# Feed-forward: a half's additions ahead of its last weight split, and the first up weights loaded during the second norm

## What was changed

Four edits go together. In `ffn_order` the additions for token tiles 0 to 6 come before the last `down` step of a half, and only that of tile 7 after it. The first three up weights get their own slots and parts, in memory that is free once the last product of the second output projection has ended, and their loads wait for that product alone. ACT rounds the first two of them between the roundings of `h3T`, after tiles 1 and 3. Their two low parts are formed on POOL (GpSimd) instead of DVE.

```diff
+FIRST_RING, FIRST_PARTS = 24576, 27648
@@ act_second_out
     for j in range(DT):
         act_cut_turned(m, act, "h3", j, m.h3T, m.col("norm2", j))
+        if j in (1, 3):
+            act_ffn_weight(m, act, j // 2)
@@
+def ffn_slot(m, n):
+    return m.ffn_first[n] if n < 3 else m.ffn_slots[n % 3]
+def ffn_cut(m, n):
+    return m.ffn_first_w[n] if n < 2 else m.ffn_w[n % 2]
+def ffn_low(m, n):
+    return m.at("ffn_first_low" if n < 2 else "ffn_w_low", n)
@@ sp_ffn
-    sp.wait_ge(*at("h3_turned", DT - 1))
+    sp.wait_ge(*at("second_mm", TT - 1, 1))
     for n in range(FFN_LOADS):
+        if n == 3:
+            sp.wait_ge(*at("h3_turned", DT - 1))
         if n >= 3:
-            sp.wait_ge(*at("ffn_w_low", n - 3))
+            sp.wait_ge(*ffn_low(m, n - 3))
...
@@ ffn_order
         for half in range(2):
-            for kk in range(FGROUP // 2):
+            for kk in range(FGROUP // 2 - 1):
                 down(g, half, kk)
-            for t in range(TT):
+
+            for t in range(TT - 1):
                 added(g, half, t)
+            down(g, half, FGROUP // 2 - 1)
+            added(g, half, TT - 1)
@@ act_ffn, dve_ffn
-    for n in range(2):
-        act_ffn_weight(m, act, n)
...
-    for n in range(2):
-        dve_ffn_weight(m, dve, n)
@@
 def pool_ffn(m, pool):
+    for n in range(2):
+        pool.wait_ge(*m.at("ffn_w_high", n))
+        pool.e.tensor_tensor(ffn_cut(m, n).low, ffn_slot(m, n), ffn_cut(m, n).high.bitcast(F32), ALU.subtract
+                             ).then_inc(*pool.done("ffn_first_low", n))
```

More of the change, by code:

```diff
@@ L82 @@
                   "lru_conv", "lru_decay_square", "lru_input", "lru_first", "lru_added", "lru_both", "peak", "share", "fold"),
-    "pool_steps": ("key_c_raw", "qk_high", "v_high"),
+    "pool_steps": ("key_c_raw", "qk_high", "v_high", "ffn_first_low"),
     "dve_start": ("rows_cleared", "vectors", "mix_scale", "low_bound", "score_cleared", "spatial", "gain_rows",
@@ L398, in second @@
         self.actT = self.split_tiles("actT", ACTT, FGROUP, T)
+        self.ffn_first = [self.view(FIRST_RING + 1024 * i, 1024) for i in range(3)]
+        self.ffn_first_w = [self.split(f"ffn_first_w{i}", FIRST_PARTS + 2048 * i, 1024) for i in range(2)]
         self.conv = [self.view(at, T) for at in CONV]
@@ L2510, in ffn_weight @@
     return feature_tile(down[k * P:(k + 2) * P, :], half * BANK, BANK), 2
+def ffn_slot(m, n):
[4 more added lines that the diff above has]
+    return m.at("ffn_first_low" if n < 2 else "ffn_w_low", n)
 def sp_ffn(m, sp):
     at = m.at
-    sp.wait_ge(*at("h3_turned", DT - 1))
+    sp.wait_ge(*at("second_mm", TT - 1, 1))
     for n in range(FFN_LOADS):
+        if n == 3:
+            sp.wait_ge(*at("h3_turned", DT - 1))
         if n >= 3:
-            sp.wait_ge(*at("ffn_w_low", n - 3))
+            sp.wait_ge(*ffn_low(m, n - 3))
         src, k = ffn_weight(m, n)
-        sp.e.dma_start(tiled(m.ffn_slots[n % 3], k), src).then_inc(*sp.landing(f"ffn_in_{n % 3}", n))
+        sp.e.dma_start(tiled(ffn_slot(m, n), k), src).then_inc(*sp.landing(f"ffn_in_{n % 3}", n))
     sp.wait_ge(*at("ffn_mm", FFN_LOADS - FGROUP - 1))
@@ L2553, in up @@
         pair = 2 * (used % 4)
-        w = m.ffn_w[at_w % 2].rearrange("p (k n) -> p k n", k=DT)
+        w = ffn_cut(m, at_w).rearrange("p (k n) -> p k n", k=DT)
         pe.claim(pair, 2)
-        pe.wait_ge(*at("ffn_w_low", at_w))
+        pe.wait_ge(*ffn_low(m, at_w))
         pe.wait_ge(*at("h3_low", DT - 1))
@@ L2565, in down @@
         at_w = 3 * FGROUP * g + 2 * FGROUP + half * FGROUP // 2 + kk
-        w = m.ffn_w[at_w % 2].rearrange("p (k n) -> p k n", k=2)
-        pe.wait_ge(*at("ffn_w_low", at_w))
+        w = ffn_cut(m, at_w).rearrange("p (k n) -> p k n", k=2)
+        pe.wait_ge(*ffn_low(m, at_w))
         pe.wait_ge(*at("act_low", g, 2 * kk + 1))
@@ L2588, in act_ffn_weight @@
         act.wait_ge(*m.at(f"ffn_in_{n % 3}", n))
-        act.e.activation(m.ffn_w[n % 2].high, m.ffn_slots[n % 3], ACT.Copy).then_inc(*act.done("ffn_w_high", n))
+        act.e.activation(ffn_cut(m, n).high, ffn_slot(m, n), ACT.Copy).then_inc(*act.done("ffn_w_high", n))
 def dve_ffn_weight(m, dve, n):
@@ L2594, in dve_ffn_weight @@
         dve.wait_ge(*m.at("ffn_w_high", n))
-        dve.e.tensor_tensor(m.ffn_w[n % 2].low, m.ffn_slots[n % 3], m.ffn_w[n % 2].high.bitcast(F32), ALU.subtract
+        dve.e.tensor_tensor(ffn_cut(m, n).low, ffn_slot(m, n), ffn_cut(m, n).high.bitcast(F32), ALU.subtract
                             ).then_inc(*dve.done("ffn_w_low", n))
```

## The computation

```python
x = x + mixed                                   # mixed = concat(attention, lru) @ w_out
h = rms_norm(x, norm2_g[l])
u = depthwise_conv(h @ w_up[l], up_conv_w[l], up_conv_b[l], 1, 1)   # w_up: 1024 x 6144
gate, val = jnp.split(u, 2, axis=-1)
x = x + (jax.nn.gelu(gate) * val) @ w_down[l]   # w_down: 3072 x 1024
return rms_norm(x, final_g)
```

## Baseline

| | before |
|---|---|
| time, median of 3 runs | 3925.3 us (3922.1 to 3927.21) |
| profiled execution: its own time | 3922.28 us |
| profiled execution: span | 3920.8 us |
| PE busy, share of the span | 3559.0 us, 91% |
| DVE busy | 2092.7 us, 53% |
| ACT busy | 1569.1 us, 40% |
| POOL busy | 571.4 us, 15% |
| mean granted TensorE clock | 0.958 |

### Its profile

How to read it: one execution, slowest core, us unless ns; L and a number is a source line. 1 busy time by engine, 2 the same in 40 slices (tenths; PEclk the granted TensorE clock), 3 DMA queues, 4 the chain that set the end, 5 groups by cost and what they waited for, 6 DMA issues and landing times. The chain is left out here.

```text
span 3920.8 us, 38165 instructions
## 1 busy us (share of the span) xinstructions
PE 3559.0 (91%) x16034; PEld 2693.8 (69%) x16034; DVE 2092.7 (53%) x2211; ACT 1569.1 (40%) x1553; POOL 571.4 (15%) x278
## 2 busy tenths in 40 slices
PE   6999889999997599999999996785898899999997
PEld 2466665358853488888888885763787787787786
DVE  1055543231222888888898886548784342342342
ACT  2011111221101477777777775236773221221221
POOL 0011110000000133333434332013000010010010
PEclk8999999999999799999999998898999999999998
DMA  5200003201232599999999997100101111111111
GB/s 193 60 20 13 17 6 115 74 24 49 85 124 97 199 384 386 385 384 388 381 389 385 387 382 249 58 27 1 44 1 44 43 49 49 43 49 49 43 49 65
DMA packets 316170, 567.45 MB, mean 145 GB/s; under 512 B 14828, under 2 KB 115168, under 8 KB 316000
## 3 DMA queue, kind: packets, MB, share of 16 engines
q1 hardware_dynamic: 311392, 548.24, 38.6%
q0 software_dynamic: 4608, 16.78, 1.7%
HBM read 539.81 MB, written 25.17 MB: 144 GB/s over the span
## 5 line engine op out<-in xcount | busy, mean ns | idle before, releaser
L1540 DVE TENSOR_TENSOR expert_w_low<-arena,expert_w_high 128x2048 fp32r<-128x2048 f32 x336 | 836.8, 2526 | 132.0 <-ACT expert_w_high L1533 131.8
L1533 ACT ACTIVATE expert_w_high<-arena 128x2048 fp32r<-128x2048 f32 x384 | 736.1, 1918 | 244.9 <-PE psum L408 202.5
L408 PE MATMUL psum<-expert_w_high,xsT_high 128*128 128x512 f32 x1024 | 404.1, 395 | 7.4 <-DVE xsT_low L1701 7.4
L408 PE MATMUL psum<-expert_w_low,xsT_high 128*128 128x512 f32 x1024 | 400.0, 391 | 0.0
L408 PE MATMUL psum<-expert_w_high,xsT_low 128*128 128x512 f32 x1024 | 399.4, 390 | 0.0
L2595 DVE TENSOR_TENSOR ffn_w_low<-arena,ffn_w_high 128x1024 fp32r<-128x1024 f32 x72 | 88.2, 1226 | 533.3 <-ACT ffn_w_high L2589 533.3
L1540 POOL TENSOR_TENSOR expert_w_low<-arena,expert_w_high 128x2048 fp32r<-128x2048 f32 x48 | 233.5, 4865 | 581.9 <-ACT expert_w_high L1533 581.9
L408 PE MATMUL psum<-h3T_high,ffn_w_high 128*128 128x512 f32 x768 | 302.2, 393 | 13.8 <-DVE arena L2694 7.3
L408 PE MATMUL psum<-h3T_high,ffn_w_low 128*128 128x512 f32 x768 | 301.5, 393 | 0.0
L408 PE MATMUL psum<-h3T_low,ffn_w_high 128*128 128x512 f32 x768 | 301.2, 392 | 0.0
L421 PE MATMUL psum<-ident,arena 128*128 128x128 f32 (+2 forms) x1328 | 189.0, 281 | 123.4 <-DVE arena L1460 37.7
(11 more groups left out here) (335 smaller groups left out, 6432.7 us busy)
## 6 DMA issues: line engine op xcount, KB each, us to landing
arena<-in_expert_w_gate SPq DMA_DIRECT2D x128, 1024.0 KB, 8.1
arena<-in_expert_w_up SPq DMA_DIRECT2D x128, 1024.0 KB, 8.2
arena<-in_expert_w_down SPq DMA_DIRECT2D x128, 1024.0 KB, 8.5
arena<-in_ada_w SPq DMA_DIRECT2D x12, 2048.0 KB, 10.3
arena<-in_w_up SPq DMA_DIRECT2D x48, 512.0 KB, 3.8
arena<-in_w_in SPq DMA_DIRECT2D x44, 512.0 KB, 3.9
arena<-in_w_down SPq DMA_DIRECT2D x24, 512.0 KB, 3.8
arena<-in_x SPq DMA_DIRECT2D x4, 1024.0 KB, 16.1
```

Source lines behind the costliest of these rows:

```text
L408: mm = pe.e.matmul(out, x, y, start=(first and n == 0 and k == 0), stop=(last and n == len(pairs) - 1 and k == 2))
L1533: act.e.activation(m.expert_w[n % CUTS].high, m.staged[n % 8], ACT.Copy).then_inc(*act.done("expert_high", n))
L1540: lane.e.tensor_tensor(m.expert_w[n % CUTS].low, m.staged[n % 8], m.expert_w[n % CUTS].high.bitcast(F32), ALU.subtract).then_inc(*lane.don ...
```

## A guess before measuring

TensorE was taken to bound the feed-forward. Pauses 16.6, clock 8.5 and start 1.5 us sum to 26.6 us off 3925.3 us, giving 3898.7 us, range 3892 to 3907 us.

## Measured

Faster: a run takes 0.76% less time than it did.

| | before | after |
|---|---|---|
| time, median | 3925.3 us (3922.1 to 3927.2, 6 runs) | 3895.1 us (3893.0 to 3896.4, 6 runs) |
| ratio | | 0.9924, 95% interval 0.9914 to 0.9935 |
| profiled execution: own time, span | 3922.28, 3920.8 us | 3896.11, 3894.6 us |
| PE busy, mean granted clock | 3559.0 us, 0.958 | 3552.4 us, 0.959 |

The kernel became 30.3 us faster, where 26.6 us were forecast.

A forecast was written before the change was run, and what follows sets the result against it.

The forecast's parts named there:

- The pauses: At five feed-forward seams TensorE waits for DVE's additions; with tiles 0 to 6 added ahead, the whole 16.6 us should go.
- The clock behind the pauses: Behind each of five seams TensorE runs at 0.59 of full speed for 4.2 us; 1.7 us a seam, 8.5 us saved.
- The start: At the first up product, early weights gain 1.5 us, as two roundings delay the h3T chain by some 1.2 us.
- POOL beside DVE: During the norm, POOL and DVE working at once can slow the start by a microsecond or two.
- The other side: Feed-forward without pauses granted clock 0.96, not 1.00: costs 33 us, about 3932 us; chance of any slower result 0.01.

## Looking back

### Why the prediction was right, and which terms were too small

The main cause of the 30.3 us is the new place of the additions at the five seams of the feed-forward (the three ends of a first half and the two ends of a group). With that reordering alone, on the kernel before, the time was 3896.5 us against 3925.9 us; with the early weights alone it was 3922.8 us, which the runs don't tell from no change. In the traces the five products (each the 48 matmuls on one weight tile) behind a seam fell from 15.85, 17.67, 15.84, 16.13 and 17.01 us to the 10.88 us of all others, 28.1 us in all; the other 2.6 us of the 30.7 us that the profiled execution gained from the end of the output projection on came at the start. The forecast sum was 26.6 us; both terms that were too small erred the same way, so nothing cancelled.

- **The pauses, forecast as 16.6 us: right.** The forecast was that DVE's additions hang behind a weight split which waits for the last product, and that seven of them fit beside that product once they stand ahead of it. After the change PE waits for no addition. One addition takes 0.69 us, one token tile of a product 6 x 0.227 = 1.36 us, so DVE has time left. Only the addition of tile 7 remains behind the split, and its bank is not wanted until seven tiles of the next product are through; seven ahead are more than the gain needs, since a kernel with only tiles 0 and 1 ahead waited for 0.9 us in all and took 3898.3 us (one run).

- **The clock behind the pauses, forecast as 8.5 us: right in kind, too small.** The time lost behind the five pauses is 28.1 us less the pauses themselves, which the chain of waits gives as 3.08, 3.64, 3.07, 3.63 and 3.08 us, 16.5 us: 11.6 us. Some 0.3 us of it at each seam is getting going again: in a kernel with only tile 0's addition ahead, TensorE lost that much beside each of its five pauses, none of which was followed by the lower clock. The rest is clock. The forecast took one seam's 1.7 us five times, from a window that held the stretch at the lower clock behind the first. The losses were 1.9, 3.2, 1.9, 1.6 and 3.1 us: a seam can lose nearly double what another one loses, with the same pause. One seam was no sample; the other four could have been read in the same trace. The windows (length, busy time of PE, PEld, DVE, ACT, POOL, clock, DMA share, GB/s) from restart to the end of the next product show it, here the second, third and last of the kernel before:

```profile
3360.87:3374.93 14.06, 14.06 (x49) 11.34 (x50) 3.48 (x6) 0.00 (x0) 0.00 (x0) 0.78 0.12 35
...
3584.70:3597.50 12.80, 12.80 (x49) 10.42 (x50) 4.04 (x7) 0.01 (x1) 0.00 (x0) 0.87 0.14 42
...
3856.04:3870.00 13.96, 13.96 (x49) 11.30 (x50) 4.04 (x7) 0.01 (x1) 0.00 (x0) 0.79 0.01 1
```

  What sets the losses apart is how long the lower level lasted. Behind the second pause (3.64 us) the clock still stood at 0.50 some 6 us after the restart; behind the fourth (3.63 us) it was back at 1.00 within 4 us. Short windows of the kernel before show it (length, PE busy, clock, DMA share, GB/s):

```profile
3360.80:3361.80 1.00, 0.93 (x2) 0.50 0.86 239
3365.80:3366.80 1.00, 1.00 (x4) 0.50 0.00 0
...
3633.70:3635.70 2.00, 1.96 (x5) 0.50 0.86 251
3635.70:3637.70 2.00, 2.00 (x9) 0.76 0.00 0
3637.70:3639.70 2.00, 2.00 (x10) 1.00 0.00 0
```

  The product behind the last pause ran at 0.79 with DMA at a share of 0.01, so the weight loads that start again at a seam are not what slows TensorE. Nor is it the burst of additions behind the pause: in the kernel with only tile 0's addition ahead, with seven of them behind a pause of 3.04 us, the next product ran at a clock of 1.00 and lost 0.3 us. The Trainium skill's page "TensorE: Matmul & The Clock Gate", section "What's actually happening", describes a gate with two rates, 1.2 and 2.4 GHz, that lowers the clock of an array that has been idle and restores it under work; the two levels in this trace, 0.50 and 1.00, agree.

- **The start, forecast as 1.5 us: right in kind, measured 2.6 us.** The forecast was that loading the weights early gains little, since the first product then waits for the chain that makes `h3T`, which the two roundings on ACT lengthen by some 1.2 us. It does wait for that chain. From the last addition of the output projection to the end of the last low part it is 16.3 us before (3069.02 to about 3085.3 us) and 17.1 us after (3073.47 to 3090.53 us), so that chain grew by 0.8 us with the two roundings inside it, not by 1.2. The first product then begins 17.2 us instead of 19.1 us after that addition, 1.9 us earlier. It also takes 13.22 instead of 13.92 us, a term that the forecast left out: from 4 to 8 us after its start the clock was 0.77 before and 0.96 after, as the kernel before and then the changed one show:

```profile
3092.13:3096.13 4.00, 4.00 (x15) 3.22 (x14) 0.00 (x0) 0.00 (x0) 0.00 (x0) 0.77 0.35 101
3094.67:3098.67 4.00, 4.00 (x18) 3.32 (x17) 0.00 (x0) 0.00 (x0) 0.00 (x0) 0.96 0.00 0
```

- **POOL beside DVE, feared to cost a microsecond or two: didn't.** With POOL forming the two low parts (2.4 us each) in the same stretch, DVE's low parts of `h3T` took 1278 ns on average, as before. The Trainium skill's page "SBUF — State Buffer", section "Who interferes with whom", says that a DVE instruction with at most one SBUF input, outside the two-port modes, doesn't contend with GpSimd; these read PSUM and one tile of SBUF, besides a column of factors, and the trace agrees.

- **The other side, a lower clock through the whole stage once the pauses are gone: didn't come.** Every product whose end the roundings show, but for the first, took 10.88 us.

### What to carry to other kernels

Look for work that frees a buffer (here the additions, which free the sums' banks) and that stands in its engine's program behind a wait for something else (here the split of a weight whose buffer the running product holds). Move that work ahead of the wait: here it gave 28 of 30 us and cost nothing that the trace shows. Count such a pause on TensorE with what follows it at the lower clock, and read that from every pause of the trace, since it ranged from 1.6 to 3.2 us for pauses of 3.1 to 3.6 us. Before hiding a load, look which chain ends next behind it: here a wait of 6.5 us for a weight became one of 4.3 us for the normed rows.

### What the runs showed of the hardware that was not expected

All ten pauses of 3.07 us and more at the seams, five in the kernel before and five in the kernel with the early weights but the old order of the additions, were followed by the lower clock and a product longer by 4.8 to 6.8 us in all, pause included. In the kernel with only tile 0's addition ahead, neither of the two pauses of 3.04 us was, nor were its three shorter ones. The two lengths are too close, and two pauses in one execution too few, to call that a dividing line. Two pauses of 3.6 us in the same execution lost 3.2 and 1.6 us because the clock stayed at 0.50 about twice as long behind the one; why it came back later there is open, and no run here was made for it.
